# Loading the first two adaLN weight blocks as fp32 from the ScalarE queue, and other PSUM banks in the conv LayerNorm stage

## The chip, the cores and the metric

The kernel runs on all 8 NeuronCores of one Trainium2 chip. Every core executes the same program on its own share of the tokens, and nothing is exchanged between them. The metric is the device time in microseconds of the slowest core. A core has five engines that run at the same time, each through its own list of instructions in order: TensorE (PE, matmuls and transposes), VectorE (DVE), ScalarE (ACT), GpSimd (POOL) and SyncE (SP). DMAs are issued by SP, ACT or POOL and carried out by 16 DMA engines that the core's queues share.

## The reference

One decoder layer on 2176 tokens per core (2048 of a prompt, and 16 running sequences of 8), model width 1024:

```
mod = silu(c) @ w_ada + b_ada                 # six blocks of 1024: sh1 sc1 gt1 sh2 sc2 gt2, per sequence
h   = rmsnorm(x, g1) * (1 + sc1) + sh1
z, glu, gates = split(h @ w_in + b_in)        # u|v, ga|gb, gA|gB
v   = layernorm(gelu(v));  a = (u * (tril(W_s) @ v + b_s)) @ w_pa + b_pa
cv  = causal_depthwise_conv31(ga * sigmoid(gb))
b   = silu(layernorm(cv)) @ w_pb + b_pb
x   = x + gt1 * ((sigmoid(gA)*a + sigmoid(gB)*b) @ w_o)
h   = rmsnorm(x, g2) * (1 + sc2) + sh2
x   = x + gt2 * ((silu(h @ w_gate) * (h @ w_up)) @ w_ffn_out);  y = rmsnorm(x, g_final)
```

All inputs and outputs are float32. The large matmuls run on bf16 copies of activations and weights.

## The kernel before, in words

The tokens are 17 tiles of 128. Activations lie feature-major in SBUF (8 chunks of 128 features by 2176 tokens). The program is written as a straight list of operations: a recorder (`Rec`) keeps for each key (a buffer, a PSUM bank, a tile) its last writer and readers, and sets semaphore waits from them. So each engine runs its instructions in the order in which the Python code writes them; `skewed` writes the stages of a tile loop so that stage `s` of tile `t` stands in step `t + s` (in the order of the stages, or with `reverse` from the last stage to the first), and `interleave` mixes two such loops.

Two stretches matter here.

**The start.** Small vectors, the conditioning rows `CC` and the spatial-gating matrix `w_s` come in by 15 small DMAs on SP, which count on one shared semaphore (`setup`): whoever waits for one of them waits for all. Ahead of them in time POOL issues the first weights: `bvH`, the adaLN blocks 0 and 1 (`ada_load`, 4 MB of fp32 in HBM each, cast to 2 MB of bf16 on the way), and the weights of the v and the u projection (`wload`, cast in the same way). When the setup has landed, PE transposes the vectors, ACT applies silu to `CC`, PE builds `cT` (silu(c), transposed, bf16) and the gating matrices, and `ada_compute(0)` and `(1)` make shift and scale of the first norm: per block 64 matmuls with a 128x128 weight tile and 17 moving columns. DVE adds the bias (`modT`), computes `bvL`, and then takes part in the first norm: for each of the 17 token tiles SP loads `xin` (three buffers, 512 KB each), ACT squares and sums (`sqj`), ACT and DVE make 1/rms (`rstd`), ACT scales (`xn`), PE transposes it in fp32, and DVE applies scale and shift (`hT`). The SP loads of `xin` reuse the scratch region of the setup, and so wait until the setup's last reader there is through. After the norm comes the v and u stage. ADA buffers 0 and 1 are filled again with blocks 2 and 3 as soon as the matmuls of blocks 0 and 1 are through.

**The conv LayerNorm stage** (`ln_stages`, with `proj_fm_gen` on `w_pb` written between its steps). Per token tile: `sa`, PE transposes the conv output with 8 bf16 matmuls into the PSUM pair PS[2] and ACT copies it to `NF`; `sb`, DVE statistics and POOL's power for 1/std; `sc`, DVE normalises `NF` and PE transposes it back in fp32 into the pair PS[3]; `sd`, ACT applies silu in 8 pieces into `CV`. The steps are written with `reverse`, so in one step stand `sd` of tile t-3, `sc` of t-2, `sb` of t-1 and `sa` of t. As soon as four tiles are through `sd` (from the seventh step on), two jobs of the `w_pb` projection follow in each step: 8 matmuls into one PSUM bank of the four banks 0 to 3, in rotation, and two DVE operations that take it out (`evac_m`). There are 40 such jobs, 8 for each of four stretches of 512 tokens and one of 128; 28 stand in the steps, 12 behind the last step.

## Time and profile before

| | |
|---|---|
| median of 3 runs | 1672.09 us (1671.76 to 1674.26) |
| the profiled execution's own time | 1671.1 us |
| span of its slowest core (first to last instruction) | 1669.9 us |
| spans of the 8 cores | 1661.8 to 1669.9 us |
| PE busy | 1448.7 us (87%) |
| DVE, ACT, POOL busy | 692.6, 433.1, 59.3 us |

Span and time differ by 1.2 us, which lies around the first and the last instruction. All views below are of the slowest core, and times are from the start of its span. The page gives each engine's share in 40 slices of 41.7 us, the chain of waits gives what the last instruction hung on, the timeline lists instructions with the idle time ahead of them in brackets and what ended it, and the table of windows gives busy times and DMA rates of a stretch.

### The profile page before, as it was taken

How to read it: one execution, taken by the hardware profiler on the slowest of the kernel's cores; microseconds unless marked ns; L12 is line 12 of the kernel's file. 1: busy time of each engine (PE TensorE's matmuls, PEld its weight loads, DVE VectorE, ACT ScalarE, POOL GpSimd, SP SyncE). 2: the span in 40 equal slices, each digit the busy share in tenths (PEclk: the TensorE clock that was granted, in tenths of full speed). 3: DMA queues.
4: the chain of work that ended last, by engine and by line, in shares of the span. 5: the costliest groups of instructions: out<-in, count | busy, mean ns of one | idle time of the engine just before them, and what ended most of it. 6: DMA issues, size and time to landing. Idle time of an engine off the chain costs nothing.

```text
span 1669.9 us, 22272 instructions; the slowest of 8 cores (1661.8 to 1669.9 us)
## 1 busy us (share of the span) xinstructions
PE 1448.7 (87%) x8640; PEld 788.6 (47%) x8640; DVE 692.6 (41%) x1041; ACT 433.1 (26%) x729; POOL 59.3 (4%) x76
## 2 busy tenths in 40 slices
PE   0338998999999799999995667798999998999995
PEld 0234334344544445444443334444555786444584
DVE  0255665320230242276665566693222364211234
ACT  0245665004104003211114443321111412211103
POOL 1100000000000000000000000000000000000000
PEclk9999999559999899999997899899999999999998
DMA  9971000930312405000000004534461556635552
GB/s 149 195 173 39 1 0 27 153 73 1 52 17 35 75 1 101 1 1 1 1 1 1 1 1 88 114 114 64 64 89 26 71 70 130 129 58 76 70 71 101
DMA packets 72967, 101.45 MB, mean 61 GB/s; under 512 B 1980, under 2 KB 49596, under 8 KB 72833
## 3 DMA queue, kind: packets, MB, share of 16 engines
q0 software_dynamic: 63248, 66.07, 27.8%
q1 hardware_dynamic: 9617, 33.97, 6.3%
q8 instruction: 70, 1.15, 0.3%
q14 instruction: 32, 0.26, 0.1%
HBM read 155.48 MB, written 12.05 MB: 100 GB/s over the span
## 4 chain that ended last, share of the span: by engine, by line
PE 78%; DVE 7%; DMA 6%; ACT 5%; issue 4%; SPq 0%; DVEq 0%; POOL 0%; ACTq 0%; POOLq 0%
PE ps L297 75%; DMA xin<-xc 3%; PE ps L300 3%; DVE ps L313 2%; DMA A<-w_s 2%; ACT sqj L310 2%; DVE ps L322 1%; DVE X L313 1%; DMA CA<-cache 1%; ACT CV L310 1%; DVE NF L319 1%; ACT xn L310 1%; DVE h2T L313 1%; ACT L310 0%; ACT rstd L310 0%
## 5 line engine op out<-in xcount | busy, mean ns | idle before, releaser
L297 PE MATMUL ps<-h2T,W 128*128 128x512 bf16 (+1 forms) x1760 | 326.9, 349 | 8.7 <-DVE X L313 7.1
L297 PE MATMUL ps<-hT,W 128*128 128x512 bf16 (+1 forms) x1600 | 303.5, 351 | 4.5 <-ACT U L310 4.5
L297 PEld LDWEIGHTS ps<-h2T,W 128*128 128x128 bf16 x1760 | 157.8, 98 | 177.6 <-issue 13.7
L297 PEld LDWEIGHTS ps<-hT,W 128*128 128x128 bf16 x1600 | 143.8, 99 | 164.3 <-issue 19.4
L297 PE MATMUL ps<-GP,DG 128*128 128x512 bf16 x864 | 188.1, 379 | 0.0
L313 DVE TENSOR_TENSOR ACTB<-ps,SG 128x512 bf16<-128x512 f32 (+1 forms) x110 | 67.0, 611 | 251.1 <-PE ps L297 242.6
L297 PE MATMUL ps<-W,ACTB 128*128 128x256 bf16 x1496 | 165.3, 273 | 1.8 <-DVE X L313 1.6
L297 PEld LDWEIGHTS ps<-W,ACTB 128*128 128x128 bf16 x1496 | 146.1, 98 | 19.5 <-issue 2.7
L322 DVE SCALAR_TENSOR_TENSOR ps<-GP,vecT,ps 128x512 f32<-128x512 bf16 x128 | 96.5, 754 | 97.7 <-PE ps L297 87.7
L297 PEld LDWEIGHTS ps<-GP,DG 128*128 128x128 bf16 x864 | 83.5, 97 | 101.1
L310 ACT ACTIVATE U<-ps,vecT 128x512 bf16<-128x512 f32 (+1 forms) x120 | 71.8, 622 | 219.0 <-PE ps L297 218.8
L310 ACT ACTIVATE SG<-ps 128x512 f32<-128x512 f32 (+1 forms) x110 | 58.5, 533 | 254.5 <-PE ps L297 254.5
L310 ACT ACTIVATE CV<-ps,vecT 128x128 bf16<-128x128 f32 (+1 forms) x176 | 74.2, 508 | 188.4 <-DVE ps L322 179.5
L310 ACT ACT_TABLE_LOAD x44 | 56.5, 1283 | 174.5 <-PE ps L297 127.9
L310 ACT ACTIVATE sqj<-X 128x1024 bf16<-128x1024 f32 x34 | 35.8, 1053 | 190.0 <-DVE X L313 172.1
L313 DVE TENSOR_TENSOR ps<-ps,GT 128x256 f32<-128x256 f32 (+1 forms) x85 | 50.1, 589 | 77.9 <-PE ps L297 77.9
L300 PE MATMUL ps<-ident,xn 128*128 128x128 f32 x136 | 33.0, 424 | 53.9 <-ACT xn L310 52.0
L297 PE MATMUL ps<-CV,W 128*128 128x512 bf16 (+1 forms) x320 | 69.9, 377 | 0.7 <-DVE SA L313 0.5
L297 PE MATMUL ps<-W,hT 128*128 128x512 bf16 x272 | 64.5, 380 | 0.8 <-ACT vr L310 0.8
L300 PE MATMUL ps<-ident,NF 128*128 128x128 f32 x136 | 23.1, 318 | 48.4 <-DVE NF L319 34.4
L297 PE MATMUL ps<-W,SA 128*128 128x512 bf16 x272 | 62.3, 387 | 1.1 <-DVE X L313 1.1
L297 PE MATMUL ps<-U,W 128*128 128x512 bf16 (+1 forms) x320 | 59.0, 347 | 0.0
(120 smaller groups left out, 1199.2 us busy)
## 6 DMA issues: line engine op xcount, KB each, us to landing
W<-w_ffn_in POOLq DMA_DIRECT2D x20, 1024.0 KB, 15.1
xin<-xc SPq DMA_DIRECT2D x34, 512.0 KB, 4.0
ADA<-w_ada POOLq DMA_DIRECT2D x6, 2048.0 KB, 38.2
W<-w_in POOLq DMA_DIRECT2D x6, 2048.0 KB, 30.8
W<-w_ffn_out POOLq DMA_DIRECT2D x8, 1408.0 KB, 13.3
y<-X SPq DMA_DIRECT2D x17, 512.0 KB, 3.1
W<-w_pa POOLq DMA_DIRECT2D x1, 2048.0 KB, 52.5
W<-w_pb POOLq DMA_DIRECT2D x1, 2048.0 KB, 25.5
```

The costliest lines, as they stand in the source:

```text
L297: R.op("pe", lambda e: e.matmul(out, lhsT=lhsT, rhs=rhs, start=start, stop=stop), reads=reads, writes=writes)
L300: R.op("pe", lambda e: e.transpose(out, in_, ident32[0:nrows, 0:nrows]), reads=list(reads) + [("ident",)], writes=writes)
L310: R.op("act", lambda e: e.activation(out=out, in_=in_, func=func, **kw), reads=reads, writes=writes)
L313: R.op(eng, lambda e: e.tensor_tensor(out=out, in0=in0, in1=in1, op=op), reads=reads, writes=writes)
L319: R.op(eng, lambda e: e.tensor_scalar(out=out, in0=in0, scalar1=s1, scalar2=s2, op0=op0, op1=op1), reads=reads, writes=writes)
L322: R.op("dve", lambda e: e.scalar_tensor_tensor(out=out, in0=in0, scalar=scalar, in1=in1, op0=op0, op1=op1), reads=reads, writes=writes)
```

## The change

Three things are edited at the start and two in the LayerNorm stage.

- Blocks 0 and 1 of `w_ada` are loaded as fp32, without a cast, by four DMAs of 2 MB (half a block each) from the ACT queue, into the regions that U, nB and SA use later. `ada_compute` for these two multiplies fp32 weights with an fp32 copy of silu(c), `cT32`, which DVE makes with one more copy. `ada_load(2)` and `(3)` go to buffers that nothing used before; the small buffer `bv32` moves into the second of them, so that `ada_load(3)` waits for `bvL`.
- The load of the u weights (`slot_u`) is written behind the first norm; on POOL's queue it now stands behind the setup's affine selects.
- `CC` is loaded ahead of the small vectors on SP.
- In the LayerNorm stage the fp32 transposes go to PS[3] for even tiles and PS[1] for odd ones, and the `w_pb` jobs use the banks 0 and 1 alone.

```diff
--- before.py
+++ after.py
@@ -249,6 +249,7 @@
     vecT = M.at("vecT", [128, KC, NVEC], F32, o); o += KC * NVEC * 4
     modT = M.at("modT", [128, 48, 17], F32, o); o += 48 * 17 * 4
     cT = M.at("cT", [128, KC, 17], BF16, o); o += 288
+    cT32 = M.at("cT32", [128, KC, 17], F32, o); o += 544
     WT = M.at("WT", [128, 4, 128], BF16, o); o += 1024
     WTS = M.at("WTS", [128, 4, 128], BF16, o); o += 1024
     ssum = M.at("ssum", [128, 64], F32, o); o += 256
@@ -368,14 +369,15 @@
     def ada_load(blk):
         dma("pool", ADA[blk % 2], wa3[:, :, blk * 1024:(blk + 1) * 1024], [], [("D", "ada", blk % 2)], ("ada", blk % 2))
 
-    def ada_compute(blk):
-        wv_ = ADA[blk % 2]
+    def ada_compute(blk, f32=False):
+        wv_ = ADA32[blk] if f32 else ADA[blk % 2]
+        ct_ = cT32 if f32 else cT
+        rk_ = [("E", "ada32", blk, 0), ("E", "ada32", blk, 1), ("cT32",)] if f32 else [("D", "ada", blk % 2), ("cT",)]
         bk = 4 + (blk % 2)
         pm = bank(bk)[:, 0:KC * 17].rearrange("p (j s) -> p j s", j=KC)
         for j in range(KC):
             for k in range(KC):
-                mm(pm[:, j, :], wv_[:, k, j * 128:(j + 1) * 128], cT[:, k, :], k == 0, k == KC - 1,
-                   [("D", "ada", blk % 2), ("cT",)], [("ps", bk)])
+                mm(pm[:, j, :], wv_[:, k, j * 128:(j + 1) * 128], ct_[:, k, :], k == 0, k == KC - 1, rk_, [("ps", bk)])
         tt_("dve", modT[:, blk * 8:(blk + 1) * 8, :], pm, vecT[:, :, R_BADA + blk:R_BADA + blk + 1].to_broadcast([128, KC, 17]),
             ALU.add, [("ps", bk), ("vecT",)], [("modT", blk)])
         if blk in (M_G1, M_G2):
@@ -387,11 +389,13 @@
 
     bvH = M.at("bvH", [1, D], BF16, OFF_D + 40960)
     dma("pool", bvH, b_in[1:2, :], [], [("E", "bvH")], ("m", 0))
-    ada_load(0)
-    ada_load(1)
+    ADA32 = [M.at("ADA32_0", [128, KC, 1024], F32, OFF_C), M.at("ADA32_1", [128, KC, 1024], F32, OFF_B)]
+    for blk in range(2):
+        for hf in range(2):
+            dma("act", ADA32[blk][:, hf * 4:(hf + 1) * 4, :], wa3[:, hf * 4:(hf + 1) * 4, blk * 1024:(blk + 1) * 1024], [],
+                [("E", "ada32", blk, hf)], ("ada32", blk, hf))
     wi3 = w_in.rearrange("(k p) n -> p k n", p=128)
     slot_v, wv_v = wload(wi3[:, :, 1024:2048], KC, 1024)
-    slot_u, wv_u = wload(wi3[:, :, 0:1024], KC, 1024)
     VEC = M.at("VEC", [NVEC, D], F32, OFF_S)
     CC = M.at("CC", [17, D], F32, OFF_S + 4096)
     WS32 = M.at("WS32", [128, 4, 128], F32, OFF_S + 8192)
@@ -403,10 +407,10 @@
     vec_srcs = [(R_BADA, 6, b_ada), (R_BIN, 6, b_in), (R_G1, 1, g_norm1), (R_LVG, 1, ln_v_g), (R_LVB, 1, ln_v_b),
                 (R_BPA, 1, b_pa), (R_CB, 1, conv_b), (R_LCG, 1, ln_c_g), (R_LCB, 1, ln_c_b), (R_BPB, 1, b_pb),
                 (R_G2, 1, g_norm2), (R_CW, 31, conv_w)]
+    dma("sp", CC, cc, [], [("S", "CC")], ("setup",))
     for r0, nr, src in vec_srcs:
         dma("sp", VEC[r0:r0 + nr, :], src, [], [("S", "VEC", r0)], ("setup",))
     vec_keys = [("S", "VEC", r0) for r0, _, _ in vec_srcs]
-    dma("sp", CC, cc, [], [("S", "CC")], ("setup",))
     dma("sp", WS32, w_s.rearrange("g t s -> t g s"), [], [("S", "WS32")], ("setup",))
     dma("sp", A8, w_s[:, 0:8, 0:8].rearrange("g b a -> b g a"), [], [("S", "A8")], ("setup",))
 
@@ -420,6 +424,7 @@
     for c in range(KC):
         tp(pc[:, c, :], CC[:, c * 128:(c + 1) * 128], 17, [("S", "CC")], [("ps", 7)])
     cp("dve", cT, pc, [("ps", 7)], [("cT",)])
+    cp("dve", cT32, pc, [("ps", 7)], [("cT32",)])
 
     pw = PS[2][:, 0:512].rearrange("p (g t) -> p g t", g=4)
     for g in range(4):
@@ -442,8 +447,8 @@
     R.op("pool", lambda e: e.affine_select(out=WTS, in_=WTf, pattern=[[0, 4], [-8, 16], [0, 8]], compare_op=ALU.is_ge, fill=0.0,
                                            base=0, channel_multiplier=1), reads=[("S", "WTf")], writes=[("WTS",)])
 
-    ada_compute(0)
-    ada_compute(1)
+    ada_compute(0, True)
+    ada_compute(1, True)
     dump("vecT", vecT, [128, KC, NVEC], [("vecT",)])
     dump("WT", WT, [128, 4, 128], [("WT",)], ) if False else None
 
@@ -548,11 +553,11 @@
     LVGs = M.at("LVGs", [128, D], F32, OFF_D + 32768)
     LVBs = M.at("LVBs", [128, D], F32, OFF_D + 36864)
     bvL = M.at("bvL", [1, D], BF16, OFF_B + 32768)
-    bv32 = M.at("bv32", [1, D], F32, OFF_B + 28672)
-    dma("sp", bv32, b_in[1:2, :], [], [("E", "bv32")], ("m", 1))
+    bv32 = M.at("bv32", [1, D], F32, OFF_D + 16384)
+    dma("sp", bv32, b_in[1:2, :], [], [("D", "ada", 1)], ("m", 1))
     dma("sp", LVGs, ln_v_g.partition_broadcast(128), [], [("E", "LVG")], ("m", 2))
     dma("sp", LVBs, ln_v_b.partition_broadcast(128), [], [("E", "LVB")], ("m", 3))
-    tt_("dve", bvL, bv32, bvH, ALU.subtract, [("E", "bv32"), ("E", "bvH")], [("E", "bvL")])
+    tt_("dve", bvL, bv32, bvH, ALU.subtract, [("D", "ada", 1), ("E", "bvH")], [("E", "bvL")])
 
     R.fence("S")
     XIN = [M.at(f"xin{i}", [128, D], F32, OFF_S + i * 4096) for i in range(3)]
@@ -568,6 +573,7 @@
         s = tt % 3
         dma("sp", XIN[s], xc[tt * 128:(tt + 1) * 128, :], [], [("S", "xin", s)], ("xin", s))
     drain(skewed(n1, pre_x))
+    slot_u, wv_u = wload(wi3[:, :, 0:1024], KC, 1024)
     ada_load(2)
     ada_load(3)
     dump("hT", hT, [128, KC, T], [("A", tt) for tt in range(NTT)])
@@ -788,8 +794,9 @@
         pa = PS[2]
         pa3 = pa.rearrange("p (c t) -> p c t", c=KC)
         ka = [("ps", 4), ("ps", 5)]
-        pc = PS[3].rearrange("p (c t) -> p c t", c=KC)
-        kc_ = [("ps", 6), ("ps", 7)]
+        pcp = 3 if tt % 2 == 0 else 1
+        pc = PS[pcp].rearrange("p (c t) -> p c t", c=KC)
+        kc_ = [("ps", 2 * pcp), ("ps", 2 * pcp + 1)]
         nf = NF[tt % 2]
         knf = ("S", "nf", tt % 2)
         col = newcol()
@@ -833,7 +840,7 @@
         next(lng, None)
         ndone = step - 3 + 1
         while done_st < len(ST512) and ndone * 128 >= ST512[done_st][0] + ST512[done_st][1]:
-            pend.append(proj_fm_gen(slot_pb, wv_pb, KC, CV, ckey, 8, evac_m, sts=[ST512[done_st]]))
+            pend.append(proj_fm_gen(slot_pb, wv_pb, KC, CV, ckey, 8, evac_m, sts=[ST512[done_st]], banks=[0, 1]))
             done_st += 1
         for _ in range(2):
             while pend:
```

What POOL issues at the start, with the work between (ADA are the bf16 blocks of `w_ada`, W the weights of v and then u). Before:

```order
L294 DMA bvH_66<-b_in 1x16x64
L294 DMA ADA_22_64<-w_ada 128x8x1024
L294 DMA ADA_23_65<-w_ada 128x8x1024
L294 DMA W_16_58<-w_in 128x8x1024
L294 DMA W_17_59<-w_in 128x8x1024
L428 AFFINE_SELECT WT_49<-WTf_70 128x512
L430 MEMSET Rm_72 8x128
L431 AFFINE_SELECT Rm_72<-Rm_72 8x128
L440 AFFINE_SELECT WTf_70<-WTf_70 128x512
L442 AFFINE_SELECT WTS_50<-WTf_70 128x512
```

And the same stretch of POOL now:

```order
L295 DMA bvH_67<-b_in 1x16x64
L295 DMA W_17_59<-w_in 128x8x1024
L433 AFFINE_SELECT WT_50<-WTf_73 128x512
L435 MEMSET Rm_75 8x128
L436 AFFINE_SELECT Rm_75<-Rm_75 8x128
L445 AFFINE_SELECT WTf_73<-WTf_73 128x512
L447 AFFINE_SELECT WTS_51<-WTf_73 128x512
L295 DMA W_18_60<-w_in 128x8x1024
L295 DMA ADA_23_65<-w_ada 128x8x1024
L295 DMA ADA_24_66<-w_ada 128x8x1024
```

Two casting loads are gone from the front, and the load of the u weights has moved behind the affine selects, ahead of blocks 2 and 3.

The first instructions of ACT before (CC is the conditioning, sqj, rstd and xn the first norm's steps):

```order
L310 ACTIVATE CC_68<-CC_68 17x1024
L310 ACTIVATE sqj_83,ssum_51<-xin_36_78 128x1024
L310 ACTIVATE rstd_52<-ssum_51,epsT_55 128x1
L310 ACTIVATE sqj_83,ssum_51<-xin_37_79 128x1024
...
L310 ACTIVATE xn_39_81<-xin_36_78,rstd_52 128x1024
```

And ACT now:

```order
L295 DMA ADA_0_26_68<-w_ada 128x4x1024 x2
L295 DMA ADA_1_27_69<-w_ada 128x4x1024 x2
L311 ACTIVATE CC_71<-CC_71 17x1024
L311 ACTIVATE sqj_86,ssum_52<-xin_39_81 128x1024
L311 ACTIVATE rstd_53<-ssum_52,epsT_56 128x1
L311 ACTIVATE sqj_86,ssum_52<-xin_40_82 128x1024
...
L311 ACTIVATE xn_42_84<-xin_39_81,rstd_53 128x1024
```

Four DMA issues stand ahead of everything; the rest keeps its order.

DVE between the setup and the first norm, now (cT and cT_7 are the bf16 and the fp32 copy of silu(c)):

```order
L326 COPY vecT_46<-ps 128x416
L326 CAST cT_48<-ps 128x136
L326 COPY cT_7_49<-ps 128x136
L326 COPY WTf_73<-ps 128x512
L326 COPY O_34_76<-ps 8x512
L314 TENSOR_TENSOR modT_47<-ps,vecT_46 128x136 x2
L318 TENSOR_SCALAR modT_47<-modT_47 128x136
L314 TENSOR_TENSOR modT_47<-modT_47,vecT_46 128x136
L314 TENSOR_TENSOR bvL_79<-bv_38_80,bvH_67 1x1024
L494 RECIPROCAL rstd_53<-rstd_53 128x1 x3
L314 TENSOR_TENSOR ps<-ps,modT_47 128x1024
```

The only row that is new is the second copy of silu(c); before as now the reciprocals of the first norm stand behind `modT` and `bvL`.

## Rows read from the trace of the kernel before

**Rows 1.** The page: span, DMA share in 40 slices, SP's queue in total.

```profile
span 1669.9 us, 22272 instructions; the slowest of 8 cores (1661.8 to 1669.9 us)
...
DMA  9971000930312405000000004534461556635552
...
q1 hardware_dynamic: 9617, 33.97, 6.3%
```

**Rows 2.** Chain of waits at the start: start us, us, what.

```profile
5.92 33.19 DMA A<-w_s
...
54.88 12.04 DMA xin<-xc
...
68.44 1.14 ACT xn L310
```

**Rows 3.** DMA queues, 0 to 40 us: packets, MB, share of 16 engines.

```profile
q0 software_dynamic: 2191, 4.37, 77.2%
```

**Rows 4.** Timeline of the setup: start us, us, engine, line, operation, [idle before <-releaser].

```profile
41.67 1.01 PE L300 MATMUL ps<-ident,CC 17*128 17x17 f32 x8 [1.36 <-ACT CC L310]
...
48.91 2.04 PE L297 MATMUL ps<-O,Rm 8*128 8x128 f32 x8 [0.93 <-DVE O L325]
...
52.14 3.56 PE L297 MATMUL ps<-cT,ADA 128*128 128x17 bf16 x128 [1.18 <-DVE WTf L325]
...
56.77 1.21 DVE L313 TENSOR_TENSOR bvL<-bv,bvH 1x1024 bf16<-1x1024 f32 x1
```

**Rows 5.** PE's groups by form: busy us, mean ns of one.

```profile
L297 PE MATMUL ps<-O,Rm 8*128 8x128 f32 x8 | 2.0, 432 | 0.9 <-DVE O L325 0.9
...
L300 PE MATMUL ps<-ident,CC 17*128 17x17 f32 x8 | 1.0, 263 | 1.4 <-ACT CC L310 1.4
```

**Rows 6.** Windows, the spatial-gating stage: busy us (x) by engine, PEclk, DMA.

```profile
293.00:374.00 81.00, 78.55 (x420) 32.73 (x421) 25.86 (x37) 1.51 (x2) 2.60 (x3) 0.50 0.73 115
```

**Rows 7.** Timeline: fp32 transposes of the first and of the second norm.

```profile
69.82 1.94 PE L300 MATMUL ps<-ident,xn 128*128 128x128 f32 x8 [14.12 <-ACT xn L310]
...
1072.31 1.04 PE L300 MATMUL ps<-ident,xnb 128*128 128x128 f32 x8
```

**Rows 8.** Timeline: tiles 2, 8 and 16 of the first norm; the v stage.

```profile
69.84 1.06 ACT L310 ACTIVATE sqj<-xin 128x1024 bf16<-128x1024 f32 x1 [0.27 <-DMA xin<-xc]
...
105.85 1.06 ACT L310 ACTIVATE sqj<-xin 128x1024 bf16<-128x1024 f32 x1
...
135.69 1.06 ACT L310 ACTIVATE sqj<-xin 128x1024 bf16<-128x1024 f32 x1
...
142.33 1.92 PE L297 MATMUL ps<-W,hT 128*128 128x512 bf16 x8
```

**Rows 9.** Who waited for whom, LayerNorm stage: us in total, times, longest.

```profile
PE ps L300 <- DVE NF L319: 34.4, 13, 2.7
...
PE ps L300 <- ACT CV L310: 14.0, 8, 4.1
```

**Rows 10.** Timeline of the LayerNorm stage's first steps.

```profile
902.63 2.90 ACT L310 ACTIVATE CV<-ps,vecT 128x128 bf16<-128x128 f32 x8
...
907.77 1.02 ACT L310 ACTIVATE NF<-ps 128x1024 f32<-128x1024 f32 x1 [2.24 <-PE ps L297]
908.69 2.90 ACT L310 ACTIVATE CV<-ps,vecT 128x128 bf16<-128x128 f32 x8
...
920.80 2.90 ACT L310 ACTIVATE CV<-ps,vecT 128x128 bf16<-128x128 f32 x8
...
925.57 4.55 PE L297 MATMUL ps<-CV,W 128*128 128x512 bf16 x16
```

**Rows 11.** Timeline: DVE's part of the jobs behind the LayerNorm stage's last step.

```profile
1029.11 0.76 DVE L322 SCALAR_TENSOR_TENSOR ps<-ps,vecT,U 128x512 f32<-128x512 f32 x1 [0.17 <-PE ps L297]
1029.97 0.69 DVE L313 TENSOR_TENSOR SA<-ps,SA 128x512 bf16<-128x512 f32 x1
1030.83 0.76 DVE L322 SCALAR_TENSOR_TENSOR ps<-ps,vecT,U 128x512 f32<-128x512 f32 x1 [0.17 <-PE ps L297]
```

## The prediction

> **What bounds the kernel now.** I read the page first, then the chain of waits, and from there the two stretches that the change touches; the rest of the program (the v and u stage, the gating, the conv, w_o and the FFN) runs the same instructions in the same order and is left out of the sum.
>
> In the first slices of the page the DMA engines are busy 9, 9 and 7 tenths and then hardly at all for a while [rows 1]: the start is bound by transfers. The chain says by which. It hangs for 33.2 us on the last small DMA of the setup, which lands at 39.1 us; then come some 15 us of small dependent work, and from 54.9 us on the loads of `xin` [rows 2]. The first `xn` runs at 68.44 us, and the v stage starts at 142.33 us [rows 2, 8]. The setup's DMAs move only half a megabyte; they are slow because POOL's casting loads use 77% of the DMA engines in these 40 us [rows 3], so that each small piece waits its turn. The LayerNorm stage is bound differently in its two halves: in the first steps PE waits for ACT's silu to leave PS[3] (14.0 us in 8 waits), in the later ones for DVE's normalising step (34.4 us in 13 waits) [rows 9].
>
> The sum is made against the profiled execution's own 1671.1 us (span 1669.9 and 1.2 around it); the median of the runs, 1672.09, is 1.0 above it.
>
> **The change part by part.**
>
> *Order of SP's small DMAs.* `CC` first: all 15 count on one semaphore, so nobody starts sooner. Nothing.
>
> *ACT's four DMAs beside the setup.* Before, the setup's pieces take turns with one other queue. Now ACT's 8 MB queue is a third, while POOL has one 2 MB load instead of four. No row shows three queues. Lower bound: nothing lost, the setup lands at 39.1 us; upper: the third queue costs as much as the second, half of 33.2 more, +16.6 us. POOL's load holds 1024 packets of 2 KB; one takes 0.772 x 40 x 16 / 2191 = 0.2255 us [rows 3], so over 16 engines it is through after 14.4 us of its own turns, and from then on there are again only two. I take the middle, +9: the setup lands at 48.1. ACT's own queue is held while it issues, but its first other work is the silu that waits for the same setup. The Trainium skill (DMA: Bandwidth & Descriptors, "Why a DMA increments its semaphore by 16 and not by 1") says that a DMA runs on the largest number of engines, up to 16, that divides its row count, 31 rows on one alone; by it the setup's single rows, the 31 of `conv_w` and the 17 of `CC` queue on one engine, and my estimate from that is +11 rather than +9, a sum of 1688. No row here tells the engines apart.
>
> *fp32 adaLN matmuls.* An fp32 matmul stands twice in the trace: the four with `Rm` are 8 instructions [rows 4]. So 2 x 64 matmuls become 256 passes. The nearest row to a pass with a 128-column fp32 weight and 17 moving columns is the transposition of `CC`: 8 in 1.01 us, the last of them 0.263 long, so one each (1.01 - 0.263) / 7 = 0.107 us [rows 4, 5]. 256 x 0.107 = 27.4 us against 3.56 for the bf16 form [rows 4], +23.8. Bounds: the bf16 pace of 0.028 (7.1 us in all), and the pace of the passes with 128 moving columns, (2.04 - 0.432) / 7 = 0.230 (58.8 us) [rows 4, 5]. The extra DVE copy (about 0.3 us) lies beside PE's transposes of `w_s`.
>
> Is that on the path? PE is not what waits there, but DVE is in order: `modT` of block 1 and `bvL` stand ahead of the reciprocal of the first norm, and without it there is no `xn`, no release of an `xin` buffer and no fourth `xin` load. Before, PE ended these matmuls at 55.70 and DVE `bvL` at 57.98 [rows 4], 2.3 us later, long before the first tile had come. Now: matmuls from 52.14 + 9 = 61.1 to 88.5, `bvL` to 90.8, first `xn` at 91.1 instead of 68.44. The three `xin` buffers are full by then and wait.
>
> *The u weights behind the setup.* This load and block 2 are issued at about 63.7 (54.5 before, +9) and move from about 65.7 on. Each needs 14.4 us of DMA, and block 3, which now waits for `bvL`, is issued at 91. Meanwhile the DMA engines have little to do between the end of ACT's load and 64 us, which before were never idle: that time is lost. At 91.1 POOL's queue has had 25.4 us, less three tiles at 128 x 0.175 / 16 = 1.4 us (0.175 us a packet, from 6.3% of 1669.9 x 16 over 9617 [rows 1]): 21.2 done of 28.9, 7.7 left, with block 3 22.1 us. The u weights themselves land long before their first use.
>
> *The first norm from there.* Beside POOL's loads a tile takes (105.85 - 69.84) / 6 = 6.0 us, later (135.69 - 105.85) / 8 = 3.73, and from the last `sqj` to the v stage it is 6.64 [rows 8]. Of a slow tile 4.6 us are POOL's, so 22.1 us make 5 slow tiles. Tile 2 starts behind the first `xn`, at 92.5; then 14 tiles: 5 x 6.0 + 9 x 3.73 = 63.6, and 6.6: the v stage at 162.7 instead of 142.3, **+20.4 us**.
>
> *LayerNorm stage, second pair for the transposes.* The steps without a projection take 908.69 - 902.63 = 6.06 us [rows 10], because `sc` of a tile waits for `sd` of the one ahead. With two pairs ACT alone is left, one copy of 1.02 and a silu of 2.90 [rows 10], 3.92 with nothing between: three periods gain 3 x 2.1 = 6.4. The first projection follows the fourth silu (at 920.80) by 4.8 us because PE's transposes stand between [rows 10]; with these done, by 3.1: 1.7 more. **-8.1 us.** The later steps don't gain: there the next `sc` stands on DVE behind the two evacuations of this step, and that chain is untouched.
>
> *LayerNorm stage, two banks instead of four.* In the steps two jobs per step have two banks, empty each time. In the 12 jobs behind them and the 4 of the last two steps a job's bank is free only after both DVE operations. One job takes 1030.83 - 1029.11 = 1.72 us now, bound by PE [rows 11]; with two banks, 1.72 of matmuls, 0.76 + 0.69 of DVE and 0.4 of hand-overs make 3.6 for two, over 3.44: about 0.1 a job, 2 us in all. **+2 us.** The stage together -6.1; bounds: -14.0, all that PE waited for silu, and +2, if ACT is late for another reason.
>
> Sum: 1671.1 + 20.4 - 6.1 = 1685.4, on the runs' level 1686.4. **I predict 1686 us, slower by 0.85%.**
>
> **The rivals.**
>
> - *The setup is not delayed* (SP's pieces go between ACT's at no cost). For it: POOL's queue holds less. Against it: one other queue was enough to hold half a megabyte for 33 us [rows 2, 3]. Everything at the start comes 9 us sooner, the state of POOL's queue at the first `xn` is the same: v stage at 153.7, in all 1671.1 + 11.4 - 6.1 + 1.0 = 1677.
> - *The clock rises during the fp32 matmuls.* The Trainium skill (TensorE: Matmul & The Clock Gate, "Part 1: The HAM clock gate") says that sustained activity lifts the clock to 2.4 GHz. The transposes of the first norm run at half the pace of those of the second, 1.94 against 1.04 us [rows 7], so PE is at 1.2 GHz at the start. Against a rise: in the gating stage PE is busy 78.6 of 81 us with small matmuls, and the granted clock stays at 0.50 [rows 6]. If it rose, 256 passes take 13.7 us, first `xn` at 77.4, POOL's queue with 35.8 us left, 7.8 slow tiles and 6.2 fast: v stage at 155.3, in all 1679.
> - *Faster.* ACT's queue takes no turns from the setup, and POOL's turns run out after its one load, so that the setup lands sooner than before, at about 33 us, and the passes run at half of 0.107. First `xn` at 62.4, v stage at about 140, in all 1671.1 - 2 - 6.1 + 1.0 = 1664. It decides from the point where the setup lands before 37 us and the fp32 block takes under 15 us together. Only rows at their friendlier ends speak for it.
> - *The setup lands 16.6 us later or more* (a full third queue, or ACT's large transfers hold up SP's issue; SP's last small DMA came through slowly before too): 1694 and up.
> - *Passes at 0.230*: 31.4 us more of PE, of which an empty POOL queue gives a few back: about 1713.
>
> **How the numbers follow.** Forecast 0.45 (its own range 1678 to 1694), setup not delayed 0.18, clock rises 0.10, faster 0.08, setup later still 0.15, slow passes 0.04. The range leaves out most of the faster case and the slow passes: **1670 to 1702**. A run of this kernel can tell 0.2%, 3.3 us, from no change. Faster: the faster case and a corner of the second rival, 0.10. Same, 1668.8 to 1675.4: the lower ends of the first two rivals, 0.08. Slower 0.82.
>
> **What would show it.** In the changed kernel's chain: the wait that ends the setup later than 39 us; 256 passes of `ADA` at about 0.107 us with the granted clock low; the first reciprocal of `rstd` directly behind `bvL`; the first `xn` near 91; the v stage near 162. In the LayerNorm stage: silu to silu 4 us instead of 6 in the first steps, no wait of the transposes for `CV`, later steps unchanged, a little idle PE behind the last step. The prediction is wrong if the setup lands at 39 us or before, if the fp32 block takes under 15 us, or if `xin` tiles run faster than 3.7 us once POOL's queue is empty.

## The result, and the profile after

The changed kernel takes 1702.54 us (median, 1701.02 to 1703.36) against 1672.17 beside it: ratio 1.0181, 95% interval 1.0169 to 1.0192, 30.4 us slower. The sign was forecast, the size was not (1686; range up to 1702). Below, each ratio is against the kernel before on the same chip; one of the chips used disturbed many executions (the start alone, the late ACT loads, the held blocks and the first timing of the banks), hence wide intervals there. The changed kernel's profiled execution took 1703.36 us, its slowest core is core 6.

First the page: span, DMA share, and two of the queues, SP's and (new) ACT's. It answers to [rows 1].

```profile
span 1702.3 us, 22454 instructions; the slowest of 8 cores (1692.1 to 1702.3 us)
...
DMA  9547100191033032200000002534343536645552
...
q1 hardware_dynamic: 9617, 33.97, 6.1%
q10 hardware_dynamic: 2112, 8.39, 1.6%
```

The span is 32.4 us longer. Where the DMA engines were busy 9, 9 and 7 tenths at the start, they are now at 9, 5 and 4: the second and third slices are no longer bound by transfers. By what, the chain of waits tells (start us, us, what), against [rows 2]:

```profile
5.91 44.30 DMA A<-w_s
...
63.34 54.78 PE ps L298 x256
```

The setup's last small DMA lands at 50.2 us instead of 39.1, and then one group of PE instructions holds the chain for 54.8 us; in the kernel before, the chain has 1.87 us of these matmuls there (`52.14 1.87 PE ps L297 x64`). In both kernels POOL's first loads are issued beside SP's small DMAs, from 1.95 us on, and not ahead of them, as the description of the start has it. The timeline of the same stretch (start us, us, engine, line, operation, [idle before <-releaser]) answers to [rows 4]:

```profile
52.77 1.00 PE L301 MATMUL ps<-ident,CC 17*128 17x17 f32 x8 [1.36 <-ACT CC L311]
...
60.01 2.04 PE L298 MATMUL ps<-O,Rm 8*128 8x128 f32 x8 [0.93 <-DVE O L326]
...
90.91 0.30 DVE L314 TENSOR_TENSOR modT<-ps,vecT 128x136 f32<-128x136 f32 x1 [27.93 <-PE ps L298]
118.22 0.30 DVE L314 TENSOR_TENSOR modT<-ps,vecT 128x136 f32<-128x136 f32 x1 [27.01 <-PE ps L298]
...
119.19 1.21 DVE L314 TENSOR_TENSOR bvL<-bv,bvH 1x1024 bf16<-1x1024 f32 x1
120.32 0.20 DVE L494 RECIPROCAL rstd<-rstd 128x1 f32<-128x1 f32 x2
120.56 1.15 ACT L311 ACTIVATE xn<-xin,rstd 128x1024 f32<-128x1024 f32 x1 [42.24 <-DVE rstd L494]
...
121.96 1.94 PE L301 MATMUL ps<-ident,xn 128*128 128x128 f32 x8 [3.85 <-ACT xn L311]
```

CC's transposition and the `O,Rm` passes cost what they cost before. DVE waits 27.9 and 27.0 us for the two fp32 blocks, and only behind `bvL` come the reciprocals; ACT had its first tiles' roots ready and waited 42 us for them. That is the in-order chain the prediction described, with an fp32 block that takes twice as long. PE's group of the fp32 passes by form (busy us, mean ns of one), and the same stretch in windows (length, busy us by engine, granted clock, DMA share, GB/s):

```profile
L298 PE MATMUL ps<-cT,ADA 128*128 128x17 f32 x256 | 54.8, 375 | 1.3 <-DVE WTf L326 1.3
```

```profile
0.00:50.00 50.00, 0.00 (x0) 0.00 (x0) 0.55 (x5) 0.00 (x0) 2.32 (x8) 1.00 0.95 236
...
63.00:91.00 28.00, 27.66 (x130) 27.68 (x130) 0.09 (x1) 4.17 (x7) 3.91 (x4) 1.00 0.85 158
91.00:118.00 27.00, 27.00 (x128) 27.00 (x127) 0.21 (x1) 0.00 (x0) 0.00 (x0) 1.00 0.32 51
...
96.00:118.00 22.00, 22.00 (x104) 22.00 (x104) 0.00 (x0) 0.00 (x0) 0.00 (x0) 1.00 0.15 29
```

256 passes in 54.78 us are 0.214 us each, not 0.107, and PE's weight loads (the second busy number) fill the whole time. The granted clock reads 1.00, but it also reads 1.00 from 0 to 50 us, in which PE ran nothing; the transposes right behind the block still take 1.94 us, as those of the first norm in [rows 7], where those of the second take 1.04, so PE ran at 1.2 GHz here. Then the norm, in ACT's timeline (tiles 2, 3, 4, 5 and 16) and PE's first v matmuls, against [rows 8]:

```profile
121.61 1.04 ACT L311 ACTIVATE sqj<-xin 128x1024 bf16<-128x1024 f32 x1
...
130.37 1.06 ACT L311 ACTIVATE sqj<-xin 128x1024 bf16<-128x1024 f32 x1 [6.19 <-DMA xin<-xc]
134.65 1.06 ACT L311 ACTIVATE sqj<-xin 128x1024 bf16<-128x1024 f32 x1 [1.71 <-DMA xin<-xc]
141.89 1.06 ACT L311 ACTIVATE sqj<-xin 128x1024 bf16<-128x1024 f32 x1 [4.67 <-DMA xin<-xc]
...
178.50 1.06 ACT L311 ACTIVATE sqj<-xin 128x1024 bf16<-128x1024 f32 x1 [0.84 <-DMA xin<-xc]
```

```profile
185.02 1.67 PE L298 MATMUL ps<-W,hT 128*128 128x512 bf16 x7
```

Three slow tiles (6.8 us each) and eleven of 3.3 us, then 6.5 us to the v stage, which starts 42.7 us late. The LayerNorm stage gives some of it back. ACT's timeline, PE's first projection, and PE's waits there (us in total, times, longest), against [rows 9, 10]:

```profile
944.25 2.90 ACT L311 ACTIVATE CV<-ps,vecT 128x128 bf16<-128x128 f32 x8
...
947.91 2.95 ACT L311 ACTIVATE CV<-ps,vecT 128x128 bf16<-128x128 f32 x8
...
955.76 2.90 ACT L311 ACTIVATE CV<-ps,vecT 128x128 bf16<-128x128 f32 x8
```

```profile
958.61 3.93 PE L298 MATMUL ps<-CV,W 128*128 128x512 bf16 x15 [0.22 <-issue]
```

```profile
PE ps L301 <- DVE NF L320: 38.6, 16, 2.9
...
PE ps L298 <- DVE SA L314: 1.6, 4, 0.6
```

Silu to silu takes (955.76 - 944.25) / 3 = 3.84 us instead of 6.06, and the 14.0 us of waits for `CV` are gone; 4.2 more stand at `NF`. Measured by steps, on the slowest cores of the two profiled executions ("from there to w_o" ends at the first matmul of the `w_o` projection):

| | predicted | measured |
|---|---|---|
| setup lands | +9 | +11.1 |
| fp32 block | 27.4 us | 54.8 us |
| first `xn` | 91.1 | 120.6 |
| first `xn` to v stage | 71.6 us | 64.5 us |
| v stage | +20.4 | +42.7 |
| v stage to LayerNorm's first `NF` | 0 | -1.1 |
| from there to w_o | -6.1 | -8.9 |
| w_o to the end | 0 | -0.3 |
| span | +14.3 | +32.4 |

### The profile page after: what moved, and what is told of

Read it like the earlier page. It is cut to its first block, busy times and chain, and to the rows that moved or that the text cites. A ratio compares the mean times of both kernels' runs of the same rounds, so it can differ in the third digit from the quotient of the medians.

```text
span 1702.3 us, 22454 instructions; the slowest of 8 cores (1692.1 to 1702.3 us)
## 1 busy us (share of the span) xinstructions
PE 1491.0 (88%) x8651; PEld 838.9 (49%) x8768; DVE 693.1 (41%) x1042; ACT 432.9 (25%) x729; POOL 58.1 (3%) x74
## 3 DMA queue, kind: packets, MB, share of 16 engines
q10 hardware_dynamic: 2112, 8.39, 1.6%
## 4 chain that ended last, share of the span: by engine, by line
PE 79%; DVE 7%; DMA 5%; issue 4%; ACT 4%; SPq 0%; DVEq 0%; POOL 0%; ACTq 0%; POOLq 0%
PE ps L298 76%; DMA A<-w_s 3%; PE ps L301 2%; DMA xin<-xc 2%; DVE ps L314 2%; ACT sqj L311 2%; DVE ps L323 1%; DVE X L314 1%; DVE NF L320 1%; DMA CA<-cache 1%; DVE h2T L314 1%; ACT xn L311 1%; ACT L311 0%; ACT rstd L311 0%; ACT CV L311 0%
## 5 line engine op out<-in xcount | busy, mean ns | idle before, releaser
L314 DVE TENSOR_TENSOR ps<-ps,GT 128x256 f32<-128x256 f32 (+1 forms) x85 | 50.2, 590 | 78.2 <-PE ps L298 78.2
L298 PE MATMUL ps<-cT,ADA 128*128 128x17 f32 (+1 forms) x512 | 61.6, 273 | 1.3 <-DVE WTf L326 1.3
L298 PEld LDWEIGHTS ps<-cT,ADA 128*128 128x128 f32 (+1 forms) x512 | 61.4, 214 | 1.6 <-issue 1.6
```

The source lines that it names most:

```text
L298: R.op("pe", lambda e: e.matmul(out, lhsT=lhsT, rhs=rhs, start=start, stop=stop), reads=reads, writes=writes)
L314: R.op(eng, lambda e: e.tensor_tensor(out=out, in0=in0, in1=in1, op=op), reads=reads, writes=writes)
```

## The experiments

The theory after the result: the fp32 block is slow because each of its 256 passes loads 128 fp32 weight columns at 0.214 us; everything else at the start follows. Rivals: the 17 moving columns or the engine's clock set the pace, or the late setup costs more than it seems.

**LayerNorm edits alone** (the kernel before with both; it separates the change's two halves).

```diff
-        pc = PS[3].rearrange("p (c t) -> p c t", c=KC)
-        kc_ = [("ps", 6), ("ps", 7)]
+        pcp = 3 if tt % 2 == 0 else 1
+        pc = PS[pcp].rearrange("p (c t) -> p c t", c=KC)
+        kc_ = [("ps", 2 * pcp), ("ps", 2 * pcp + 1)]
...
-            pend.append(proj_fm_gen(slot_pb, wv_pb, KC, CV, ckey, 8, evac_m, sts=[ST512[done_st]]))
+            pend.append(proj_fm_gen(slot_pb, wv_pb, KC, CV, ckey, 8, evac_m, sts=[ST512[done_st]], banks=[0, 1]))
```

> The kernel before with only the two edits of the LayerNorm stage (second PSUM pair, two banks for the projection). In the changed kernel the stage took 9 us less from its first copy to the start of w_o. Theory 'the edits add up': about 1663 us. The term of the prediction was -6.1: 1666. Rival 'the gain hangs on the other clock phase that the late start brought': between 1666 and 1672.

Measured 1660.88 us, ratio 0.9941 (0.9927 to 0.9954): -10.9 us. From the stage's first `NF` to w_o the trace has 150.5 us against 161.0 before: 9.8 of the gain lie ahead of the first projection. PE's waits for `CV` in the stage are gone (14.0 us before); half of that comes back at `NF`, where DVE is next (41.8 us against 34.4).

**The start alone** (the changed kernel with the LayerNorm stage of before).

```diff
-        pcp = 3 if tt % 2 == 0 else 1
-        pc = PS[pcp].rearrange("p (c t) -> p c t", c=KC)
-        kc_ = [("ps", 2 * pcp), ("ps", 2 * pcp + 1)]
+        pc = PS[3].rearrange("p (c t) -> p c t", c=KC)
+        kc_ = [("ps", 6), ("ps", 7)]
...
-            pend.append(proj_fm_gen(slot_pb, wv_pb, KC, CV, ckey, 8, evac_m, sts=[ST512[done_st]], banks=[0, 1]))
+            pend.append(proj_fm_gen(slot_pb, wv_pb, KC, CV, ckey, 8, evac_m, sts=[ST512[done_st]]))
```

> The changed kernel with the LayerNorm stage as it was before, so the start's part of the change alone. Theory (the two parts add: the LayerNorm edits alone measured -10.9 us): 1702.5 + 10.9 = 1713 us, the v stage at 185 us as in the changed kernel. Rival (the LayerNorm edits are worth less behind the later start, because the stage's other waits move too): 1706 to 1710 us. By the prediction's own terms for the start (+20.4) it would have been 1693 us.

Measured 1710.16 us, ratio 1.0228 (1.0180 to 1.0276). The sum of the halves would be 1.0181 + 0.0059 = 1.0240, inside the interval, which does not exclude the rival's 1706 to 1710 us by itself. The traces speak against the rival if all cores are taken. From `NF` to w_o the median of the eight cores is 160.6 us here and 150.3 in the changed kernel, so the edits are worth 10.3 us behind the later start; behind the early one it is 161.0 before and 150.9 with the edits alone, 10.1 us. (The slowest cores alone would give 8.9 and 10.5, but the cores of one execution lie up to 2.8 us apart here.) What the measured time lies below the sum, 3 us, stands ahead of the stage in the trace: the slowest core's v stage starts at 180.8 us and not at 185.0.

**A cast between** (the changed kernel; DVE casts the fp32 blocks to bf16, and the matmuls take bf16 weights).

```diff
-        wv_ = ADA32[blk] if f32 else ADA[blk % 2]
-        ct_ = cT32 if f32 else cT
+        wv_ = ADAC[blk] if f32 else ADA[blk % 2]
+        ct_ = cT
...
+        cp("dve", ADAC[blk][:, hf * 4:(hf + 1) * 4, :], ADA32[blk][:, hf * 4:(hf + 1) * 4, :],
+           [("E", "ada32", blk, hf)], [("E", "adac", blk, hf)])
```

> The changed kernel with the two fp32 blocks cast to bf16 by DVE (four copies, two before the setup's first copy, two behind it), and the matmuls of blocks 0 and 1 in bf16. Loads, queues and the LayerNorm stage stay. Theory 'passes' (the 54.8 us of fp32 passes ahead of the first reciprocal are the loss): the first xn comes at about 75 to 80 us instead of 120.6, the v stage at 148 to 155 instead of 185, in all 1665 to 1672. Theory 'queues' (the third DMA queue and the late setup are the loss): the v stage still behind 170, in all 1688 or more.

Measured 1672.35 us, ratio 1.0006 (0.9996 to 1.0016): the whole loss is gone with the passes. Its timeline (DVE, PE, POOL, ACT):

```profile
60.96 5.38 DVE L326 CAST ADAC<-ADA 128x4096 bf16<-128x4096 f32 x2
...
61.17 3.01 POOL L453 TENSOR_SCALAR_AFFINE_SELECT WTf<-WTf 128x512 f32<-128x512 f32 x1 [6.04 <-DVE WTf L326]
61.19 1.86 PE L298 MATMUL ps<-cT,ADAC 128*128 128x17 bf16 x64 [1.08 <-DVE WTf L326]
64.31 2.96 POOL L455 TENSOR_SCALAR_AFFINE_SELECT WTS<-WTf 128x512 bf16<-128x512 f32 x1
...
78.73 1.13 ACT L311 ACTIVATE xn<-xin,rstd 128x1024 f32<-128x1024 f32 x1
```

In the kernel before, the same two operations of POOL:

```profile
52.02 1.09 POOL L440 TENSOR_SCALAR_AFFINE_SELECT WTf<-WTf 128x512 f32<-128x512 f32 x1 [6.04 <-DVE WTf L325]
...
53.23 1.09 POOL L442 TENSOR_SCALAR_AFFINE_SELECT WTS<-WTf 128x512 bf16<-128x512 f32 x1
```

A bf16 block is 1.86 us where the fp32 one is 27.4. The v stage starts 11.9 us later than before (154.3), and the LayerNorm edits give that back. The late setup is not all of it: the setup lands at 48.3, 9.2 us later than before, and beside DVE's casts POOL's two affine selects take 3.01 and 2.96 us instead of 1.09 each, which holds the loads of `xin` for another 3.8. So some 30 us of the changed kernel's time are the passes; what the late setup costs by itself this run does not separate.

**What sets the pace of a pass** (the changed kernel; block 0 with 64 weight columns, block 1 with one moving column, and a third fp32 block behind the u and v matmuls).

```diff
+                w_ = ADA32[blk][:, k, j * 128:j * 128 + (64 if blk == 0 else 128)]
+                mm(pm[:, j, :], w_, cT32[:, k, :] if blk == 0 else cT32[:, k, 0:1], k == 0, k == KC - 1, rk_, [("ps", bk)])
...
+            mm(pm6[:, j, :], LVGs[:, j * 128:(j + 1) * 128], cT32[:, k, :], k == 0, k == KC - 1, [("E", "LVG"), ("cT32",)], [("ps", 6)])
```

> Measures what sets the 0.214 us of one fp32 pass. The changed kernel, in which block 0 uses only the left 64 of each 128 weight columns (17 moving columns), block 1 all 128 weight columns but 1 moving column, and 64 more fp32 matmuls (128 weight columns, 17 moving) stand behind the v and u stage, where the granted clock was 1.0; shift and scale are therefore not computed in full. If the load of the fp32 weights sets it: block 0 at 0.107 us a pass, block 1 at 0.214. If the moving columns set it: block 0 at 0.214, block 1 far below. If it is a fixed cost of an fp32 pass: both at 0.214. The extra block: 0.107 if the pace goes with the clock and the clock holds, 0.214 if it doesn't go with the clock or the clock falls at once.

PE's groups by form, then the third block's own instructions in windows (length, busy us of PE, PEld and DVE, granted clock):

```profile
L298 PE MATMUL ps<-cT,ADA 128*128 128x1 f32 x128 | 27.5, 352 | 0.0
L298 PE MATMUL ps<-cT,ADA 128*64 128x17 f32 x128 | 13.8, 268 | 1.3 <-DVE WTf L326 1.3
```

```profile
317.00:320.00 3.00, 2.90 (x27) 2.95 (x27) 0.00 (x0) 1.00 0.00 0
320.00:322.00 2.00, 2.00 (x18) 2.00 (x17) 0.00 (x0) 0.84 0.00 0
322.00:330.00 8.00, 8.00 (x39) 8.00 (x39) 0.00 (x0) 0.50 0.00 0
330.00:341.00 11.00, 10.65 (x50) 10.54 (x50) 0.00 (x0) 0.50 0.01 1
```

One moving column costs as much as 17 (0.214), half the weight columns half (0.107): the load of the weight columns sets the pace. Behind the u and v matmuls the clock is granted in full (2.4 GHz), and a pass takes 2.90 / 27 = 0.107 us; then the grant falls to 0.50 (1.2 GHz) while PE runs nothing but these passes without a gap, and one takes 10.65 / 50 = 0.213. So this block did not hold the clock up; it ran into the lower level. The rival with the rising clock is refuted here, and in the changed kernel by the 1.94 us of the transposes behind the block. By the formula of the Trainium skill (TensorE: Matmul & The Clock Gate, "LDWEIGHTS (loading the stationary operand)"), columns divided by 1.2, my estimate for 128 columns is 107 ns, whatever the rows. The fp32 pass takes that at the full clock and twice that at the half, and the bf16 pass of [rows 4] took 0.028 us; the formula does not tell these cases apart, and the measurement decides.

**Rows or operation** (the changed kernel; block 0 contracted over 17 rows of the weights).

```diff
+        nr = 17 if blk == 0 else 128
...
+                w_ = ADA32[blk][0:nr, k, j * 128:(j + 1) * 128]
+                mm(pm[:, j, :], w_, cT32[0:nr, k, :], k == 0, k == KC - 1, rk_, [("ps", bk)])
```

> A probe of why the nearest row misled: the changed kernel with block 0 of the fp32 adaLN matmuls contracted over 17 rows of the weights instead of 128 (128 columns, 17 moving columns as before), block 1 whole; no bias is added to either, so shift and scale of the first norm are not computed in full. The transposition of CC, taken as the nearest row, has 17 rows of weights too and paces at 0.107 us. Theory (a matmul's pass loads its 128 fp32 columns in 0.214 us whatever the rows; a transposition's load is half as long): 128 passes of block 0 at 0.214, 27.4 us, both blocks 54.8 as in the changed kernel. Rival (17 rows load twice as fast as 128): block 0 at 0.107, 13.7 us, the two blocks 41 us and the v stage some 10 us sooner.

PE's groups by form on core 0:

```profile
L298 PE MATMUL ps<-cT,ADA 17*128 17x17 f32 x128 | 27.5, 370 | 1.3 <-DVE WTf L326 1.3
...
L301 PE MATMUL ps<-ident,CC 17*128 17x17 f32 x8 | 1.0, 262 | 1.4 <-ACT CC L311 1.4
```

With the very shape of the CC transposition (17 x 128 weights, 17 moving columns) a matmul's pass takes 27.5 / 128 = 0.215 us, and the transposition (1.0 - 0.262) / 7 = 0.105, as in [rows 4, 5] but for rounding. The operation makes the difference, not the shape: the row that looked nearest was of another kind. Why a transposition's pass is twice as fast no run here shows.

**ACT's loads behind the setup** (the changed kernel; the four issues moved behind the silu of CC).

```diff
     act(CC, CC, AF.Silu, [("S", "CC")], [("S", "CC")])
+    for blk in range(2):
+        for hf in range(2):
+            dma("act", ADA32[blk][:, hf * 4:(hf + 1) * 4, :], wa3[:, hf * 4:(hf + 1) * 4, blk * 1024:(blk + 1) * 1024], [],
+                [("E", "ada32", blk, hf)], ("ada32", blk, hf))
```

> The changed kernel with ACT's four fp32 loads issued behind the silu of CC, so that only POOL's one casting load lies beside the setup's small DMAs. Theory (the third queue is what delays the setup): the setup lands at about 32 us instead of 50.3, sooner than the 39.2 of the kernel before, as POOL then has one load of weights instead of four. The fp32 blocks come in from 33 us on; 2112 packets at about 0.2 us on 16 engines are 27 us, beside POOL's second load some more, so the fp32 matmuls start at 62 to 66 us, as in the changed kernel (63.3), and the whole is 1700 to 1705 us. Rival (ACT's queue does not delay the setup; it is the order of SP's DMAs, CC first): the setup at about 50 us again, the loads behind it, matmuls at 80 us and the whole at about 1718 us.

Measured 1684.02 us, ratio 1.0064 (1.0036 to 1.0092) where the change as it is has 1.0181, so some 20 us faster. The chain:

```profile
6.61 20.93 DMA A<-w_s
28.13 16.86 DMA ADA<-w_ada
45.12 54.80 PE ps L298 x256
```

The third queue is what delays the setup: without it that lands at 27.5, with it at 50.2 us. The forecasts of 62 to 66 us for the matmuls and of 1700 us or more for the whole were misses: block 0 needs only the first two of the four loads, and those were in at 45.0. The passes then take their 54.8 us unchanged.

**The setup's long pieces on more engines** (the kernel before, both LayerNorm edits, `conv_w` loaded as 16 and 15 rows, `CC` as 16 and 1).

```diff
+    dma("sp", VEC[R_CW:R_CW + 16, :], conv_w[0:16, :], [], [("S", "VEC", R_CW)], ("setup",))
+    dma("sp", VEC[R_CW + 16:R_CW + 31, :], conv_w[16:31, :], [], [("S", "VEC", R_CW + 16)], ("setup",))
...
+    dma("sp", CC[0:16, :], cc[0:16, :], [], [("S", "CC")], ("setup",))
+    dma("sp", CC[16:17, :], cc[16:17, :], [], [("S", "CC1")], ("setup",))
```

> The kernel before with the LayerNorm edits, and the setup's two odd transfers split: conv_w in 16 and 15 rows, CC in 16 and 1. Theory 'one engine' (a DMA of 31 or 17 rows runs on one DMA engine, whose turns with POOL's loads make the setup late): the setup lands at 20 to 24 us instead of 39, the first xn comes some 12 us sooner, and the whole takes 1650 to 1658. Rival 'bytes in turn' (the setup is late because all of it shares with POOL's loads): the setup stays near 39, in all as the LayerNorm edits alone.

Measured 1653.81 us, ratio 0.9897 (0.9882 to 0.9912). Its timeline:

```profile
24.36 1.07 PE L300 MATMUL ps<-ident,VEC 52*128 52x52 f32 x8 [24.36 <-DMA A<-w_s]
```

The same bytes land 15 us sooner. By the rule that the prediction quoted from the Trainium skill (DMA: Bandwidth & Descriptors, "Why a DMA increments its semaphore by 16 and not by 1"), 31 and 17 rows go through one engine each and 16 through sixteen; the landing agrees, though no view here tells the single engines apart. That the prediction's estimate from this rule for the third queue, +11, came so near to +11.1 shows less: its working is not given. The v stage gains only 8.8 us (133.6): the norm's tiles still share the DMA engines with POOL's loads.

**Blocks 2 and 3 held** (the version above; these two casting loads wait for tile 13 of the norm).

```diff
-    ada_load(2)
-    ada_load(3)
+    ada_load(2, [("A", 13)])
+    ada_load(3, [("A", 13)])
```

> The kernel before with both LayerNorm edits, conv_w and CC split so that their rows spread over more engines (together measured 1653.8 us), and POOL's casting loads of blocks 2 and 3 held until tile 13 of the first norm is transposed. Theory (beside POOL's loads a tile of the norm takes 6.0 us, without them 3.7; the norm is bound by transfers): the v stage starts at 105 to 125 us instead of 133.6, the whole at 1628 to 1645 us, unless blocks 2 and 3 are then awaited by someone. Rival (the norm waits for the four loads at the front of POOL's queue, the adaLN blocks 0 and 1 and the weights of v and u, and blocks 2 and 3 only come behind these): the v stage stays within 3 us of 133 us and the whole at 1651 to 1655 us.

Measured 1636.4 us (median, 1635.80 to 1649.07), ratio 0.9806 (0.9740 to 0.9872). ACT's timeline on core 0 (tiles 3 and 16), and the v stage:

```profile
63.14 1.06 ACT L310 ACTIVATE sqj<-xin 128x1024 bf16<-128x1024 f32 x1 [5.72 <-DMA xin<-xc]
...
108.29 1.06 ACT L310 ACTIVATE sqj<-xin 128x1024 bf16<-128x1024 f32 x1 [1.14 <-DMA xin<-xc]
```

```profile
114.98 2.60 PE L297 MATMUL ps<-W,hT 128*128 128x512 bf16 x7 [0.22 <-issue]
```

13 tiles at 3.47 us, the last seven of them at 3.35: as POOL's queue empties the slow tiles are gone, as the theory had it. This version beats both kernels.

**The u weights held too** (as above, and the load of the u weights waits for tile 7).

```diff
+    slot_u, wv_u = wload(wi3[:, :, 0:1024], KC, 1024, [("A", 7)])
+    ada_load(2, [("A", 13)])
```

> The version with both LayerNorm edits, the split rows and blocks 2 and 3 held (v stage at 115 to 117 us), and now the u weights held too, until tile 7 of the first norm is transposed. Theory (the first xin tiles come in beside POOL's queue, which then has 14.4 us less work): first xn at 45 to 50 us instead of 53, v stage at 108 to 114 us, the whole 3 to 8 us below the version without this edit, so 1628 to 1633 us where before takes 1669. Rival (the tiles are then bound by ACT, DVE and PE, 3.2 to 3.7 us each, so only the start gains, and the v stage awaits u): within 3 us of the version without it, 1634 to 1638 us.

Measured 1639.58 us, ratio 0.9815 (0.9802 to 0.9829): no gain over the version above. The theory fails: the first `xn` stays at 53.5 us, because the tiles still come in beside the three loads that are left, and the v stage starts at 121.8, with a gap of 8.7 us on PE where the u weights move.

**The u weights' place alone** (the kernel before, that load moved behind the norm's code as in the change).

```diff
-    slot_u, wv_u = wload(wi3[:, :, 0:1024], KC, 1024)
...
     drain(skewed(n1, pre_x))
+    slot_u, wv_u = wload(wi3[:, :, 0:1024], KC, 1024)
```

> The kernel before with one edit of the change alone: the load of the u weights issued behind the first norm's code, so that POOL's queue holds three loads ahead of the setup and not four. Theory (the norm shares the DMA engines with whatever POOL's queue holds, and a load that is only moved within the queue moves nothing): setup within 1 us of 39 us, first xn within 2 us of 68 us, v stage within 3 us of 142 us, the whole within 3 us of before. Rival (fewer loads ahead of xin bring the first xn sooner and more slow tiles later, or the queue runs dry between): v stage 4 to 10 us sooner or later, and the time with it.

Measured 1671.41 us, ratio 1.0004 (0.9994 to 1.0014); setup at 39.5, first `xn` at 66.8, v stage at 141.8. As the theory had it, a load that was only moved within POOL's full queue moved nothing.

**Two banks alone** (the kernel before with that edit), in two comparisons:

```diff
-            pend.append(proj_fm_gen(slot_pb, wv_pb, KC, CV, ckey, 8, evac_m, sts=[ST512[done_st]]))
+            pend.append(proj_fm_gen(slot_pb, wv_pb, KC, CV, ckey, 8, evac_m, sts=[ST512[done_st]], banks=[0, 1]))
```

> The kernel before with one edit, the jobs of the w_pb projection on banks 0 and 1 alone instead of four. By the prediction +2 us (1673.8), all of it in the 16 jobs that no LayerNorm step lies beside: 0.1 us a job, PE idle there behind DVE. Rival (PE waits with two banks by no more than the 0.7 us that the end of the stage shows in the changed kernel): +0.7 us or less, 1672.5 us.

> The kernel before with the two banks for the w_pb jobs alone, timed a second time, since the first comparison (ratio 1.0042, 1.0006 to 1.0079) left open whether it costs 0.6 us (as the trace has it: from the first step of the stage to the w_o matmuls 161.6 us against 161.0) or several. Theory: +0.6 us. The prediction: +2 us. Rival (something outside the stage, which one trace doesn't show): +4 us or more.

Measured ratios 1.0042 (1.0006 to 1.0079) and, the second time, 1.0001 (0.9991 to 1.0010), which by its much narrower interval is between -1.5 and +1.7 us. PE's waits in the stage of the second:

```profile
PE ps L300 <- DVE NF L319: 34.5, 13, 2.7
...
PE ps L300 <- ACT CV L310: 14.0, 8, 4.1
...
PE ps L297 <- DVE SA L313: 1.6, 4, 0.5
```

The waits for the banks (`SA`) grow from 0.5 us in the kernel before to 1.6, and the two large ones stay as in [rows 9]. The term of +2 was too large; from the first `NF` to w_o the first comparison's trace has 161.6 us against 161.0 on the slowest cores, +0.6, and over all eight cores the medians are 161.1 in the first and 161.6 in the second against 161.0.

## Why the prediction was right in its sign and wrong in its size

*What failed is the step "fp32 adaLN matmuls".* Its count, 256 passes, was right, and so were the chain behind it (`modT`, `bvL`, reciprocal, `xn`) and its starting point within 2.2 us; its price per pass was half of the real one, 0.107 against 0.214 us. Both prices stood in the prediction, the upper one (0.230) from `O,Rm`, a true fp32 matmul, and I chose the lower because the shape of the CC transposition was nearer [rows 4, 5]. The probe with that very shape shows that a matmul's pass takes twice as long as a transposition's. The term was put at 27.4 us and measured 54.8; with it the first `xn` comes out at 63.3 + 54.8 + 2.4 = 120.5, where it was measured (120.56). The rival "passes at 0.230" had the right mechanism and got a chance of 0.04; its 1713 us lie above the result because 0.214 is less, the norm gave back more, and so did the LayerNorm stage.

*ACT's four DMAs beside the setup*: +9 forecast, +11.1 measured, and the run with these loads moved shows that they are the cause. The +9 was the middle between two bounds, so that it came near is in part luck.

*The first norm from there*: 7.1 us shorter than forecast. With `xn` 29.5 us later, POOL's queue had emptied itself of the u weights and block 2 (the DMA share from 96 to 118 us is 0.15), so only block 3 stood in the way: three slow tiles instead of five. That is the prediction's own rule, and gives 2 x (6.0 - 3.73) = 4.5 us. The rest is pace: the three slow tiles took 6.8 us and not 6.0 (+2.3), the eleven free ones 3.33 and not 3.73 (-4.4), which the prediction had named as a sign of being wrong. Its 3.73 [rows 8] had caught one more slow tile: of those eight the first took 6.38 us and the other seven (135.69 - 112.23) / 7 = 3.35, as the tile behind 105.85 in the kernel before shows. (The issue of the u weights was put at 63.7, where 54.5 + 9 is 63.5; nothing hangs on that.)

```profile
112.23 1.06 ACT L310 ACTIVATE sqj<-xin 128x1024 bf16<-128x1024 f32 x1 [3.80 <-DMA xin<-xc]
```

*LayerNorm stage*: the second pair was forecast at -8.1; up to the first projection the changed kernel gains 8.6 (33.0 us from the first `NF` before, 24.4 now), and the edits alone 9.8. The later steps stayed as they were, as forecast: from the first projection to w_o 128.0 us before and 127.6 now. Two banks cost some 0.6 us by the traces, not 2. The term was also rounded up: 1.72 + 0.76 + 0.69 + 0.4 = 3.57 over 3.44 is 0.065 us a job and 1.0 us for 16 jobs. PE waits at four places alone, in the changed kernel all among the eight short jobs of the last 128 tokens; the jobs of 512 tokens, by whose times all 16 were priced, have none.

*The rivals.* "Setup not delayed" and "the clock rises" are refuted by the trace of the changed kernel, "faster" with them. "The setup lands 16.6 us later or more" is too: it was 11.1. Its "1694 and up" holds the measured time, but by the passes and not by its own mechanism.

## What to carry to other kernels

Price an operation by a row of the same operation, and only then by one of the same shape: an fp32 transposition is no measure of an fp32 matmul. The matmuls with 17 moving columns were bound by their weight loads here, so that fp32 weights cost two passes of 0.214 us where bf16 cost one of 0.028; the cast that the load did on its way was worth 50 us of PE time. Small DMAs that everything waits for should not be left to take turns with bulk loads, and bulk loads that nobody needs yet should be held: together with the LayerNorm edits that gave 2%. Moving bulk loads elsewhere did not: another place in POOL's queue gave nothing (ratio 1.0004), and a third queue made the setup 11 us later.

## What was not expected of the hardware

- A pass of an fp32 transposition and one of an fp32 matmul of the same shape took 0.107 and 0.215 us.
- At the program's start a bf16 pass with 128 columns took 0.028 us and an fp32 pass 7.7 times as long.
- With PE busy without a gap on fp32 passes, the granted clock fell from 1.00 to 0.50, and a pass went from 0.107 to 0.213 us.
- Beside DVE's fp32-to-bf16 casts an affine select on POOL took 3.0 us instead of 1.09.
- A load without a cast took nearly as long on the DMA engines as the casting one: 2112 packets in 1.6% of 16 x 1702.3 us are 0.206 us each, against 0.2255 [rows 3], and about as many packets a block (1056 and 1024). Moving the two blocks to another queue and type saved little DMA time, 13.6 us a block on 16 engines against 14.4.
